# Sixteen unused bytes behind each split weight tile in a streaming-encoder layer

**Profiler page.** The page is one execution under the profiler, slowest core; times in us unless marked ns, Lnnn a source line. Parts: engine busy times, 40 slices in busy tenths (PEclk is TensorE's granted clock), DMA queues, the critical chain, the costliest instruction groups (busy, mean ns, idle before and its releaser), DMA issues.

```text
span 2096.6 us, 36640 instructions
## 1 busy us (share of the span) xinstructions
PE 2052.9 (98%) x15803; PEld 1983.2 (95%) x15803; DVE 1229.7 (59%) x1312; ACT 895.7 (43%) x864; POOL 34.0 (2%) x44
## 2 busy tenths in 40 slices
PE   5999999999999999999999999999999999999998
PEld 5999999999999999999999999888888888899998
DVE  5477644543544457577474445677877777744443
ACT  4444433344446443355444434544444444433332
POOL 2000000000000000000000000000000000000000
PEclk8999999999999999999999999999999999999999
DMA  7555444366455865656565355656555655556563
GB/s 220 162 177 190 137 133 134 111 205 200 151 172 176 299 198 189 213 161 190 177 194 163 121 160 166 218 178 200 188 179 193 200 181 180 181 199 194 188 195 125
DMA packets 358511, 377.43 MB, mean 180 GB/s; under 512 B 11913, under 2 KB 354723, under 8 KB 357123
## 3 DMA queue, kind: packets, MB, share of 16 engines
q1 hardware_dynamic: 354771, 353.36, 52.9%
q0 software_dynamic: 3632, 22.42, 2.9%
HBM read 364.75 MB, written 11.01 MB: 179 GB/s over the span
## 4 chain that ended last, share of the span: by engine, by line
PE 95%; DVE 2%; ACT 1%; issue 1%; DMA 0%; POOL 0%; SPq 0%; DVEq 0%; ACTq 0%
PE bank L1701 22%; PE bank L1703 22%; PE bank L1702 22%; PE bank L1735 15%; PE bank L1737 8%; PE bank L1912 1%; PE bank L1859 1%; DVE w_lo L974 1%; PE bank L2115 1%; PE bank L2096 1%; ACT w_hi L457 0%; DVE tmp L1018 0%; DVE x_home L1024 0%; PE bank L1846 0%; PE bank L1778 0%
## 5 line engine op out<-in xcount | busy, mean ns | idle before, releaser
L974 DVE TENSOR_TENSOR w_lo<-raw,w_hi 128x2048 fp32r<-128x2048 f32 (+1 forms) x352 | 763.8, 2170 | 630.3 <-ACT w_hi L457 629.8
L457 ACT ACTIVATE w_hi<-raw 128x2048 fp32r<-128x2048 f32 (+1 forms) x354 | 644.1, 1820 | 1105.8 <-PE bank L1703 827.3
L1701 PE MATMUL bank<-x_home,w_hi 128*128 128x256 f32 x2304 | 653.1, 283 | 18.3 <-DVE x_home L1024 15.2
L1703 PE MATMUL bank<-x_home,w_lo 128*128 128x256 f32 x2304 | 648.0, 281 | 0.0
L1702 PE MATMUL bank<-x_home,w_hi 128*128 128x256 f32 x2304 | 646.9, 281 | 0.0
L1735 PE MATMUL bank<-x_home,w_hi 128*128 128x512 f32 x1408 | 488.7, 391 | 3.6 <-DVE x_home L1583 2.2
L1701 PEld LDWEIGHTS bank<-x_home,w_hi 128*128 128x128 f32 x2304 | 436.2, 189 | 21.0 <-issue 13.3
L1702 PEld LDWEIGHTS bank<-x_home,w_hi 128*128 128x128 f32 x2304 | 437.0, 190 | 0.2
L1703 PEld LDWEIGHTS bank<-x_home,w_lo 128*128 128x128 f32 x2304 | 436.1, 189 | 0.0
L1737 PE MATMUL bank<-x_home,w_lo 128*128 128x256 f32 x1408 | 397.6, 282 | 0.0
L1735 PEld LDWEIGHTS bank<-x_home,w_hi 128*128 128x128 f32 x1408 | 264.4, 188 | 59.4 <-DVE xT L988 1.7
(11 more groups left out here) (279 smaller groups left out, 2182.9 us busy)
## 6 DMA issues: line engine op xcount, KB each, us to landing
raw<-in_w_in SPq DMA_DIRECT2D x53, 2048.0 KB, 8.6
raw<-in_ffn_up SPq DMA_DIRECT2D x44, 2048.0 KB, 8.0
raw<-in_ffn_down SPq DMA_DIRECT2D x32, 1408.0 KB, 6.5
raw<-in_xa_wkv SPq DMA_DIRECT2D x16, 2048.0 KB, 8.9
raw<-in_w_br SPq DMA_DIRECT2D x8, 2048.0 KB, 8.3
raw<-in_w_out SPq DMA_DIRECT2D x8, 2048.0 KB, 8.7
raw<-in_xa_wq SPq DMA_DIRECT2D x8, 2048.0 KB, 8.1
raw<-in_xa_wo SPq DMA_DIRECT2D x8, 2048.0 KB, 8.1
```

What stands on the lines that cost most here:

```text
L457: return nc.scalar.activation(out_, in_, func, **kw)
L974: tt(split_out(w_lo, kind, half), halves(raw, kind, half, par), split_out(w_hi, kind, half).bitcast(f32), ALU.subtract).then_inc(lo_ready, 1)
L1701: mm(o, w[0], x[0], start=start, stop=False)
L1703: return mm(o, w[1], x[0], start=False, stop=stop)
```

**Starting point.**

| what | value |
|---|---|
| time, median of 3 runs | 2097.6 us (2096.66 to 2097.91) |
| time of the profiled execution | 2098.79 us |
| its span | 2096.6 us |
| mean granted TensorE clock | 0.992 |
| TensorE matmul busy | 2052.9 us (98%), 15803 matmuls |
| TensorE weight load busy | 1983.2 us (95%), 15803 loads |
| VectorE busy | 1229.7 us (59%); L974 (w_lo) 352 times, 2170 ns each |
| ScalarE busy | 895.7 us (43%); L457 (w_hi) 354 times, 1820 ns each |
| DMA | 377.43 MB, mean 180 GB/s |

**Reference program.**

```python
def _layer(x, mem):                      # cut to what matters
    h = rmsnorm(x)                       # 1: hybrid mixer
    t = h @ w_in                         # 2048 -> IN_WIDTH, split into the inputs of three mixers and three gates
    ...
    merged = gate_a * (y_a @ wb_a) + gate_b * (y_b @ wb_b) + gate_c * (y_c @ wb_c)
    x = x + merged @ w_out
    q = rmsnorm(x) @ wq                  # 2: cross-attention into 256 memory tokens
    k, v = split(rmsnorm(mem) @ wkv)
    x = x + attention(q, k, v) @ wo
    up = causal_dwconv(rmsnorm(x) @ w_up)    # 3: gated MLP, D_FF = 5632
    g, u = split(up)
    return x + (silu(g) * u) @ w_down
```

**Modification.** Each 128-column piece of `w_hi` and `w_lo` takes 132 elements (528 bytes) of a partition where it took 128 (512 bytes), and in the token-major phases each 256-column piece takes 264. The four (or eight) elements behind a piece are neither written nor read. The two tensors grow by 512 bytes a partition each, so all that is allocated behind them begins 1024 bytes later. The outputs of the split become patterns of pieces with a gap. `raw` and the activations keep their layout.

```diff
+        WS = P + 4
+        CS = CW + 2 * 4
         raw = sb("raw", [P, 2, KC * CW])
-        w_hi = sb("w_hi", [P, 2, KC * P], f32r)
-        w_lo = sb("w_lo", [P, 2, KC * P], f32r)
+        w_hi = sb("w_hi", [P, 2, KC * WS], f32r)
+        w_lo = sb("w_lo", [P, 2, KC * WS], f32r)
...
         def halves(tile, kind, half, slot):
             if kind == TM_:
-                return tile[:, slot, half * (KC // 2) * CW:(half + 1) * (KC // 2) * CW]
+                return tile[:, slot, half * (KC // 2) * CW:(half + 1) * (KC // 2) * CW].rearrange("p (k n) -> p k n", n=CW)
...
         def split_out(tile, kind, half):
             if kind == TM_:
-                return tile[:, half, :]
+                return tile[:, half, 0:KC // 2 * CS].rearrange("p (k n) -> p k n", n=CS)[:, :, 0:CW]
             k = DG if kind == DOWN else KC
-            return tile[:, half, 0:k * P].rearrange("p (k n) -> p k n", n=P)
+            return tile[:, half, 0:k * WS].rearrange("p (k n) -> p k n", n=WS)[:, :, 0:P]
...
-                        w = [t[:, half, k * CW:(k + 1) * CW] for t in (w_hi, w_lo)]
+                        w = [t[:, half, k * CS:k * CS + CW] for t in (w_hi, w_lo)]
...
-                        mm(o[:, :].rearrange("p (j s) -> p j s", j=2), w_hi[:, half, k * P:(k + 1) * P], acts[:, :, k, :],
+                        mm(o[:, :].rearrange("p (j s) -> p j s", j=2), w_hi[:, half, k * WS:k * WS + P], acts[:, :, k, :],
                            start=k == 0, stop=False)
-                        last = mm(o[:, SEQ:2 * SEQ], w_lo[:, half, k * P:(k + 1) * P], acts[:, 0, k, :], start=False, stop=k == KC - 1)
+                        last = mm(o[:, SEQ:2 * SEQ], w_lo[:, half, k * WS:k * WS + P], acts[:, 0, k, :], start=False, stop=k == KC - 1)
...
-                        w = [t[:, half, k * P:(k + 1) * P] for t in (w_hi, w_lo)]
+                        w = [t[:, half, k * WS:k * WS + P] for t in (w_hi, w_lo)]
```

**Outcome.** The kernel now needs 0.55% more time.

| | before | after |
|---|---|---|
| time, median | 2097.76 us (2096.66 to 2098.26, 4 runs) | 2109.14 us (2108.13 to 2109.52, 4 runs) |
| ratio | | 1.0055, 95% interval 1.004 to 1.007 |
| span of the profiled execution | 2096.6 us | 2106.0 us |
| mean granted TensorE clock | 0.992 | 0.993 |

The changed kernel is slower by 11.4 us, 0.55%. First the page of the changed kernel: engine, busy time and instructions, then groups with busy time, mean ns of one, and idle time before. All its lines are two numbers further down than before, so L976 answers to L974 and L1737 to L1735.

The account below looks back on a forecast made before the run. The prediction took TensorE, through the spacing of matmuls on split tiles, to bound the kernel. It summed 2097.6 + 0 (weight starts) + 1.4 (filling) to about 2099 us, range 2086 to 2116 us.

Parts of the forecast that it names:

- likeliest case: Whole kernel: time within 0.2% of before, chance 0.46, against 0.22 for faster and 0.32 for slower by over 0.2%.
- What bounds the kernel: TensorE, where the change acts: nearly only matmuls reading the split tiles follow one another, so their spacing counts.
- Filling off the path: Writing the split tiles: off the path, but gapped writes could lengthen the subtraction and matmul waits by 1 or 2 us.
- Weight starts cost nothing: Matmuls on split weights: moving weight tile starts against the activations leaves the spacing as it was, 0 us.
- the reading: Trace of x_hl against act_hl: a 32-byte shift on the moving side is worth 0.3 ns per matmul at most.
- The way to end slower: Weight tiles off their old boundary take longer to read; 1 ns over some 14,600 matmuls gives about 2112 us.

**Why the prediction was right in its range and wrong in its likeliest case.**

The forecast was 2099 us with a range of 2086 to 2116 us and a chance of 0.46 for no change; the time is 2109.14 us, inside the range and on the side to which it gave 0.32.

**What bounds the kernel: right.** Nearly the whole chain of waits is matmuls on split weights, and the loss lies in their spacing. TensorE's granted clock is 0.992 before and 0.993 after, so it is not a matter of the clock.

**Filling off the path, 1 or 2 us at most: right in kind, over-sized.** It added 1.4 us for writes with gaps. The subtraction takes 2170 ns in both kernels, and the waits for it are 1.3 and 1.3 us after, against 1.5 and 1.4: the term is 0.

**Weight starts cost nothing, "0 us there": wrong, and this is the step that failed.** The main cause of the outcome is that the spacing of the matmuls depends on where weight tile and activation tile start. Before, every tile met the activations at the same offset, and the up projection kept one short spacing, 346.5 ns for each pair of matmuls. With the pads the tiles meet them at sixteen offsets, and a pair takes 339.8 to 360.6 ns by tile, 351.5 on average. 5.0 ns times 1408 pairs is 7.1 us, and the phase grew from 495.96 to 502.82 us. The down projection adds 1.3 us and the branch projection (BR) 0.9; the query projection (Q) gains 1.7, and the other phases move by 0.5 us or less, some up and some down. With the tiles close together but the tensors as large as in the change the kernel took 2096.68 us, so it is not the space; with 32-byte pads, where no tile starts on an odd multiple of 16 bytes, it took 2110.94 us, so it is not that either; with all tiles moved by one constant 16 bytes, and no gaps to write around, it took 2113.97 us, so neither the gaps nor the variation is needed for a loss.

**Why the reading misled.** The forecast compared `x_hl`, 32 bytes into its home, with `act_hl`, which has no such shift, found 117.0 and 116.7 ns, and took that for a comparison of two offsets. It was not one. As the program is laid out, `w_hi` begins at byte 49280 of a partition, `x_hl` at 82080, `y_hl` at 194976 and `act_hl` at 129440: each of the three lies 32 bytes above a multiple of 256 bytes from `w_hi`. In the changed kernel `y_hl` gives the same spacing as `x_hl` tile by tile within 0.6 ns, and `act_hl` agrees from tile 4 to 9 within 2 ns.

Nor was 116.7 ns the only spacing of `act_hl`. Timeline of the kernel before, early in the down projection: two matmuls that are eleven triples apart (a triple is the three matmuls of one weight tile), and the place, behind the first twelve half units (eleven weight tiles each), where four transposes come between:

```profile
1860.22 0.28 PE L1701 MATMUL bank<-act_hl,w_hi 128*128 128x256 f32 x1
...
1864.18 0.28 PE L1701 MATMUL bank<-act_hl,w_hi 128*128 128x256 f32 x1
...
1884.70 0.60 PE L2200 MATMUL bank<-ident,tmp 128*128 128x128 f32 x4
```

3.96 us over 11 triples is 360 ns, 120.0 ns per matmul. Up to these transposes every half unit has 360 ns, behind them every one has 350, at the same tile starts and with a granted clock of 1.00 on both sides. The forecast had read the later stretch alone. A contrast of the same size stood between phases with other starts. Timeline of the kernel before, three triples each of the last gate projection GC (`x_hl`, 32), of BR (`y_hl`) and of Q (`x_q`, 96):

```profile
727.07 0.28 PE L1701 MATMUL bank<-x_home,w_hi 128*128 128x256 f32 x1
...
728.12 0.28 PE L1701 MATMUL bank<-x_home,w_hi 128*128 128x256 f32 x1
...
800.03 0.28 PE L1701 MATMUL bank<-y_hl,w_hi 128*128 128x256 f32 x1
...
801.08 0.28 PE L1701 MATMUL bank<-y_hl,w_hi 128*128 128x256 f32 x1
...
1040.04 0.28 PE L1701 MATMUL bank<-x_home,w_hi 128*128 128x256 f32 x1
...
1041.12 0.29 PE L1701 MATMUL bank<-x_home,w_hi 128*128 128x256 f32 x1
```

1.05, 1.05 and 1.08 us: 350, 350 and 360 ns per triple. Over the whole phases the output projection WO (start 64) has 353 and the attention's output projection XO (start 16) 355. So spacings differed by up to 10 ns per triple before anything was changed, from phase to phase and within one. Q, with its poor start, is also the phase that gained most, from about 360 to 353 ns: the pads pull every phase towards the average of all offsets, 353 or so. Seen from there, the phases with 350 and the up projection with 346.5 had something to lose.

**The way to end slower: right in direction, size near.** A nanosecond per matmul was put at 14.6 us and 2112 us. The time came out at 0.8 ns per matmul (11.4 / 14.6). That it came so near is in part luck: the loss is not spread over all matmuls, but most of it lies in the 2816 of the up projection, some 2.4 ns each. It was told as a weight tile that takes longer to read off its old boundary; that part the runs do not bear out, since some tiles off the boundary became faster (339.8 ns for tile 1).

The Trainium skill, SBUF — State Buffer, section Who interferes with whom, says that TensorE has two independent SBUF read ports, for the moving operand and for LDWEIGHTS, and that "PE and ACT never wait on anyone". It is told of engines that disturb one another, and to that the runs agree: the spacing by tile is the same in both halves of the units, to 0.4 ns, whatever the other engines do. That starts do not matter does not follow from it: they are worth 339.8 to 360.6 ns per pair here, and the measurement decides. The Trainium skill, TensorE: Matmul & The Clock Gate, section Back-to-back issue gap, gives 262 cycles at 2.4 GHz for 256 columns as the gap of an isolated matmul, by estimate 109 ns. The trace, where each matmul has a weight load of its own, shows 116.7 ns (350 per triple) at a granted clock of 0.99.

**What stays open.** Which bits of the two addresses count, what inside the chip makes the matmuls wait, and what decides into which spacing a phase settles, is not known. It is not the relative start alone: with the activations of the up projection padded in step, so that this was constant, pairs alternated between 344.1 and 356.5 ns; and at one relative start of 16 bytes a pair took 346.6 ns where the activations had been moved, but 352.6 on average where the weight tiles had. Nor is it the addresses alone: with these activations moved to byte 144 in the kernel before, executions of the one program took 2096 to 2106 us, and the profiled one, of 2105.39 us, had 353.1 ns on average; with all weight tiles moved by 16 bytes the up projection went from 346.7 to 353.3 ns within the phase.

**What to carry to other kernels.**

Where back-to-back matmuls bound the time, as here, treat the byte starts of the held and of the moving tile as a parameter of the kernel: in these runs they were worth several per cent of a spacing. Pad or move either only with the spacing read afterwards, tile by tile and phase by phase. Before comparing two offsets in a trace, work out the real addresses; a tensor "without a shift" may have the same start as one with. And do not take one short window for a phase: read the spacing behind each break too, as it can settle anew there. A layout that takes each tile to another offset gave the average of all: good for a phase with a poor spacing (Q, from 360 to 353 ns per triple), bad for one whose spacing was short (the up projection, from 346.5 to 351.5 ns per pair).

**What the runs showed of the hardware that was not expected.**

- The start of a weight tile, moved in steps of 16 bytes, decided on up to 6% of a pair's spacing: 339.8 ns at one tile start, 360.6 at another, the same in every half unit but the first few.
- Moving the activations from 32 to 16 changed how a pair's time is divided (228.3 + 118.1 ns to 225.0 + 121.6), but not the sum (346.5 and 346.6).
- With tiles at a common offset TensorE kept one steady spacing for many half units and then another: 360 ns per triple in the first twelve half units of the down projection before, 350 behind four transposes that came between. With the padded tiles every half unit of GC and BR had 353.3 to 353.8 ns per triple.
- One program with all its tiles at constant offsets can so take different times: with the activations of the up projection at 16 its executions took 2095.51 to 2117.13 us, at 144 they took 2095.97 to 2106.01, while the kernel before stayed within 2094.75 to 2100.01 us beside them. Of the slowest of these executions there is no trace, so their spacing is not shown.
